# Second-layer attention in another order, earlier turns in an expert step, halved first loads, and memory keys and values in other places

## The diff under test

Six things change together.

- Start: x is loaded in two column halves, the first weight unit in two halves between them, the gains on another queue, and memory later.
- Order of units: the layer-1 unit pairs for the memory keys and values of layer 2 (two half-height units) become one unit of keys, multiplied after the memory scores of layer 1, and one of values, multiplied after the output projection of layer 1.
- The layer-2 query for memory is projected after the second block of queries and keys; the value projection is cut in two and lies between score products.
- Attention of layer 2: probabilities go unnormalised through the turn and the value product, whose result has tokens on partitions; it is multiplied by the reciprocals, then turned. Group 0 goes through before groups 1 and 2 are ready, and turns of later groups lie among other products.
- Experts: the turn after step two comes ahead of the gate product of step three, and both other engines take its result sooner.
- End: all four additions of gathered rows stand together after the last turn; the clear of the slots starts after the first-layer units are used.

```diff
-            sp.dma_start(x[:], x_in[0].rearrange("(t p) d -> p t d", p=P)).then_inc(x_loaded, 16)
+            x_half(0)
+            first = unit_view(raw[0], 4, 512)
+            sp.dma_start(first[:, 0:2], units[0][:, 0:2]).then_inc(first_landed, 16)
+            x_half(1)
+            sp.dma_start(first[:, 2:4], units[0][:, 2:4]).then_inc(weights_landed[0], 16)
...
+            for k in range(4):
+                if k % 2 == 0:
+                    pe.wait_ge(turned_lo, k // 2 + 1)
+                    if k == 0:
+                        pe.wait_ge(first_lo, 1)
+                    else:
+                        pe.wait_ge(weights_lo, 1)
+                for t in range(TB):
+                    ins = passes(bank[t][:], [a[:, k, t * P:(t + 1) * P] for a in hT], [a[:, k, :] for a in u],
+                                 k == 0, False)
...
+            def mem_keys(n, b):
+                u = unit(n, KT, MEM_W)
+                for i in range(2):
+                    for k in range(KT):
+                        ins = passes(bank[b][:, i * TOK:(i + 1) * TOK], [a[:, k, i * P:(i + 1) * P] for a in u],
+                                     [a[:, k, :] for a in mem1T], k == 0, k == KT - 1)
+                ins.then_inc(weights_used, 1)
+
+            def mem_values(n, b):
+                u = unit(n, KT, MEM_W)
+                for t in range(TB):
+                    for k in range(KT):
+                        ins = passes(bank[b][:, t * MEM_W:(t + 1) * MEM_W], [a[:, k, t * P:(t + 1) * P] for a in mem1T],
+                                     [a[:, k, :] for a in u], k == 0, k == KT - 1)
+                ins.then_inc(weights_used, 1)
...
-            pe.wait_ge(turned_lo, 12)
-            mem_kv(U_KV1, (4, 5, 6, 7))
...
             mem_scores()
+            mem_keys(U_K1, 6)
...
             finish_out(U_OUT0)
+            mem_values(U_V1, 4)
...
+            pe.wait_ge(kv_dve, 2)
             to_T(xn)
...
             chunk(U_B0, 512, (0, 1), 16)
+            chunk(U_B1, 512, (5, 6))
             mem_query(U_BQM, (2, 3))
-            chunk(U_B1, 512, (5, 6))
-            mem_scores()
-            project(U_BV, 0, KT, SKV * HD, hT, (7, 0), True, True).then_inc(weights_used, 1)
...
+            scores(0, (7, 0))
+            u = unit(U_BV, KT, SKV * HD)
+            values(0, u)
+            pe.wait_ge(sscaled, 2)
+            scores(1, (7, 0))
+            values(4, u).then_inc(weights_used, 1)
+            pe.wait_ge(sscaled, 4)
+            scores(2, (7, 0))
+            mem_turn(0)
...
+            for n in range(GROUP):
+                if n >= 2:
+                    prob_value(n - 2)
+                prob_turn(n)
+            prob_value(2)
+            prob_value(3)
             pe.wait_ge(sscaled, SH)
             start_out(U_OUT1)
-            for n in range(SH + 1):
-                if n < SH:
-                    if n % GROUP == 0:
-                        pe.wait_ge(snorm, n // GROUP + 1)
...
+            out_turn(0)
+            for n in range(GROUP, SH):
+                if n >= GROUP + 2:
+                    prob_value(n - 2)
+                prob_turn(n)
...
+            for g in range(SH // GROUP):
+                pe.wait_ge(mainT_lo, 4 + g)
+                u = unit(U_OUT1 + 1 + g, 2, D)
+                for i in range(2):
+                    ins = row_products(u, i, 2 * g + i, mT, OUT_BANKS, g == 2 and i == 1)
+                    if g == 0 and i == 0:
+                        out_turn(2)
+                ins.then_inc(weights_used, 1)
...
+                pe.wait_ge(e_act_ready, done + 3)
+                expert_turn(True)
                 pe.wait_ge(e_silu_ready, done + 3)
                 expert_gate_up(GATE_BANKS, U_STEP + 24, m, par, False)
-                pe.wait_ge(e_act_ready, done + 3)
-                expert_turn(True)
...
-            def group_norm(g):
+            def rows_normed(g):
                 dve.wait_ge(sprob, 2 * GROUP * (g + 1))
                 dve.wait_ge(ssink, g + 1)
                 den = swa[:, 2, 2 * GROUP * g:2 * GROUP * (g + 1)]
                 then(V.tensor_tensor(den, den, swa[:, 3, 2 * GROUP * g:2 * GROUP * (g + 1)], ADD))
                 then(V.reciprocal(den, den))
+                dve.wait_ge(sout, GROUP * (g + 1))
...
+                V.tensor_tensor(rows, bank[SWA_O[g]][:].rearrange("p (t i d) -> p t i d", t=TB, i=GROUP), scale,
+                                MUL).then_inc(snorm, 1)
...
                     splits(n + 8, 2, m)
                     down_lo(turns + 7, False)
-                    add_tokens(2)
-                    add_tokens(3)
+                    for i in range(2 * TB):
+                        add_tokens(i)
```

More of the change, by code:

```diff
@@ L159, in build @@
         squares_of_mem = sb_at("squares_of_mem", [P, TB, D], F32, E0 + 8192)
+        mem1T = [sb_at(f"mem1T_{h}", [P, KT, TOK], F32R, E0 + 28672 + 8192 * i) for i, h in enumerate(("hi", "lo"))]
         z = sb_at("gla_z", [P, TB, A_QM], F32, E0)
@@ L208, in build @@
         weights_landed = [sem(f"weights_landed{i}") for i in range(RING)]
+        second_rows_landed = [sem(f"second_rows_landed{g}") for g in range(SH // GROUP)]
         weights_hi, weights_lo, weights_used = sem("weights_hi"), sem("weights_lo"), sem("weights_used")
@@ L268, in build, with head_rows @@
         halves = lambda ap, c0, w: [tiles(ap, 0, 4, c0, w), tiles(ap, 4, 4, c0, w)]
[L269 to L273, removed]
+        units = halves(wa, 1536, 512) + halves(wa, 0, 512) + halves(w_mem_kv[0], 0, 512)
+        units += halves(wa, 512, 512) + halves(wa, 1024, 512) + [tiles(wa, 0, 8, A_QM, MEM_W)]
+        units += halves(wa, 2048, A_QM - 2048) + [tiles(w_mem_kv[1], 0, 8, 0, MEM_W)]
+        units += [tiles(wo[0], 2 * p, 2, 0, D) for p in OUT_PAIRS] + [tiles(w_mem_kv[1], 0, 8, MEM_W, MEM_W)]
         assert len(units) == U_FFN
         ffn_gu = [tiles(wgu, 0, 8, 0, F_STEP), tiles(wgu, 0, 8, F_DENSE, F_STEP)]
[L276 to L279, removed]
+        tail = halves(wb, 0, 512) + halves(wb, 512, 512)
+        tail += [tiles(wb, 0, 8, B_QK + SKV * HD, MEM_W), tiles(wb, 0, 8, B_QK, SKV * HD)]
+        tail += [tiles(wo[1], 2 * OUT_PAIRS[0], 2, 0, D)]
+        def head_rows(g, r):
+            a, b = (Q_PAIRS[2 * g + i][r] for i in range(2))
+            return wo[1][a * HD:(2 * b - a) * HD, :].rearrange("(k q) c -> q k c", k=2)[0:HD]
+        assert U_B0 + len(tail) + SH // GROUP == U_EXP and U_B0 + len(tail) == U_OUT1 + 1
         def unit_view(buf, nk, w):
@@ L298, in qk_pieces @@
             return [(qk[:, t, 10:11], src[:, 0:1]), (qk[:, t, 7:12:2], src[:, 1:4]), (qk[:, t, 12:16], src[:, 4:8])]
+        on_act = [0, 1, 2, 3, 4, 6, 8, 10]
+        on_dve = [n for n in range(SH) if n not in on_act]
+        sp_copies = {n: ("act", i + 1) for i, n in enumerate(on_act)}
+        sp_copies.update({n: ("dve", i + 1) for i, n in enumerate(on_dve)})
         block = ctx.enter_context(nc.Block())
@@ L574, in mem_scores, with mem_turn @@
                     ins.then_inc(mscore, 1)
[L576 to L586, removed]
+            def mem_turn(t):
+                pe.wait_ge(mnorm, 2 * layer[0] + t + 1)
+                for par in range(2):
+                    b = bank[1 + 2 * t + par]
+                    for i in range(2):
+                        for mb in range(TB):
+                            c = (2 * i + mb) * P
+                            ins = tr(b[:, c:c + P], mp[:, t, par, i, mb * P:(mb + 1) * P], ident[:])
+                    ins.then_inc(mturn, 1)
             def mem_outputs(b):
@@ L604, in seed, with row_products @@
                         mm(bank[banks[2 * t + h]][:], ident[:], x[:, t, h * 512:(h + 1) * 512], start=True, stop=False)
+            def row_products(u, i, k, st, banks, last):
+                for t in range(TB):
+                    for h in range(2):
+                        s = [a[:, k, t * P:(t + 1) * P] for a in st]
+                        ins = passes(bank[banks[2 * t + h]][:], s, [a[:, i, h * 512:(h + 1) * 512] for a in u],
+                                     False, last)
+                return ins
             def rows_product(u, k_of, st, banks, last):
                 for i in range(2):
[L609 to L613, removed]
+                    ins = row_products(u, i, k_of + i, st, banks, last and i == 1)
                 return ins
@@ L698, in _ @@
                 for i in range(2):
+                    if t == 0 and i == 1:
+                        pe.wait_ge(kv_act, 2)
                     if t == 1:
@@ L805, in _, with scores @@
                 ins.then_inc(sturn, 1)
-            mem_turn()
+            pe.wait_ge(proj_act, 9)
+            pe.wait_ge(proj_dve, 9)
+            mem_scores()
             pe.wait_ge(sturned_a, 2)
             pe.wait_ge(sturned_d, 2)
[L809 to L813, removed]
+            def scores(j, banks):
                 for par in range(2):
@@ L820, in _, with values @@
                     ins.then_inc(sscore, 1)
+            def values(k0, u):
```

(165 more changed lines are left out.)

182 lines of the change are left out of this document (81 added, 101 removed).

## The program it belongs to

```python
for i in range(2):
    h = rms_norm(x, mix_norm[i]); mem_n = rms_norm(mem, mem_norm[i])
    if i == 0:   # gated linear attention, 4 heads, chunks of 64
        q, k, v, g_lr, r, qm = split(h @ w_in_a)
        main = rms_norm(gla_chunked(q, k, v, log_sigmoid(g_lr @ gate_w + gate_b) / 16)) * silu(r)
    else:        # 12 query heads, 4 key heads of 64; window 128, a sink logit per head
        q, k, v, qm = split(h @ w_in_b)
        main = sliding_window_gqa_sinks(rope(q), rope(k), v, sinks)
    mem_out = softmax_attention(qm, mem_n @ w_mem_kv[i])      # 4 heads, 256 memory tokens
    x = x + concat(main, mem_out) @ w_out[i]
    h = rms_norm(x, ffn_norm[i])
    x = x + (swiglu(h) if i == 0 else top2_of_8_experts(h))   # dense 2816; experts 3584 each
return rms_norm(x, final_norm)
```

## Where the time went without the edit

| | |
|---|---|
| time, median of 3 | 1446.64 us (1445.11 to 1450.76) |
| the profiled execution, its own time | 1447.47 us |
| its span | 1445.8 us |
| TensorE busy | 1396.7 us, 97% |
| VectorE busy | 1118.0 us, 77% |
| ScalarE busy | 970.7 us, 67% |
| weights moved | 425.45 MB read, 305 GB/s over the span |

### One profiled run, no edit

One profiled execution on the slowest core, in us unless ns is written; L12 is line 12 of the kernel. 1 busy time (PEld: TensorE's weight loads), 2 busy tenths in 40 slices (PEclk: granted clock), 3 DMA queues, 4 the chain that ended last, 5 costly groups with the idle time before them and its releaser, 6 DMA issues.

```text
span 1445.8 us, 19332 instructions
## 1 busy us (share of the span) xinstructions
PE 1396.7 (97%) x7107; PEld 1174.9 (81%) x7107; DVE 1118.0 (77%) x925; ACT 970.7 (67%) x1217; POOL 34.0 (2%) x61
## 2 busy tenths in 40 slices
PE   6999999999988999999999999999999999999997
PEld 5896799998867887888778888887888888888785
DVE  5555654545676788888879988988988998898797
ACT  6454644434546677777768777876877877787675
POOL 2000200000000100000000000000000000000200
PEclk9999999999998999999999999999999999999999
DMA  8451775555413899999999999999999999999994
GB/s 293 164 175 40 274 276 182 182 196 175 162 43 116 325 385 379 355 393 381 358 362 393 361 379 404 370 372 373 386 366 383 392 369 374 409 358 383 399 386 149
DMA packets 147513, 441.73 MB, mean 306 GB/s; under 512 B 7296, under 2 KB 34000, under 8 KB 147440
## 3 DMA queue, kind: packets, MB, share of 16 engines
q1 hardware_dynamic: 142480, 423.22, 78.8%
q0 software_dynamic: 4672, 16.42, 2.9%
q10 hardware_dynamic: 288, 1.05, 0.2%
HBM read 425.45 MB, written 15.20 MB: 305 GB/s over the span
## 4 chain that ended last, share of the span: by engine, by line
PE 86%; DVE 5%; DMA 4%; issue 3%; ACT 2%; SPq 0%; DVEq 0%; ACTq 0%
PE bank L500 27%; PE bank L502 26%; PE bank L501 26%; DMA weights_raw<-in_exp_w_down 2%; PE bank L886 1%; DMA weights_raw<-in_exp_w_gate_up 1%; DVE weights_lo L1896 1%; ACT weights_hi L1015 1%; DMA weights_raw<-in_w_in_a 1%; ACT swa_scores L1264 0%; PE bank L928 0%; ACT mem_probs L1087 0%; PE bank L520 0%; DVE swa_scores L1703 0%; DVE weights_lo L1406 0%
## 5 line engine op out<-in xcount | busy, mean ns | idle before, releaser
L1015 ACT ACTIVATE weights_hi<-weights_raw 128x1024 fp32r<-128x1024 f32 (+1 forms) x796 | 793.8, 1054 | 279.1 <-DMA weights_raw<-in_exp_w_gate_up 180.4
L1896 DVE TENSOR_TENSOR weights_lo<-weights_raw,weights_hi 128x2048 fp32r<-128x2048 f32 x328 | 744.5, 2290 | 101.6 <-ACT weights_hi L1015 100.4
L500 PE MATMUL bank<-weights_hi,hT_hi 128*128 128x512 f32 (+2 forms) x1024 | 400.3, 391 | 12.3 <-DVE weights_lo L1406 4.6
L502 PE MATMUL bank<-weights_lo,hT_hi 128*128 128x512 f32 (+2 forms) x1024 | 396.7, 387 | 0.0
L501 PE MATMUL bank<-weights_hi,hT_lo 128*128 128x512 f32 (+2 forms) x1024 | 396.6, 387 | 0.0
L500 PE MATMUL bank<-weights_hi,mT_hi 128*128 128x512 f32 (+1 forms) x632 | 244.9, 387 | 2.5 <-DVE weights_lo L1896 1.3
L502 PE MATMUL bank<-weights_lo,mT_hi 128*128 128x512 f32 (+1 forms) x632 | 242.8, 384 | 0.0
L501 PE MATMUL bank<-weights_hi,mT_lo 128*128 128x512 f32 (+1 forms) x632 | 242.7, 384 | 0.0
L500 PEld LDWEIGHTS bank<-weights_hi,hT_hi 128*128 128x128 f32 x1024 | 193.1, 189 | 52.8 <-issue 9.5
L502 PEld LDWEIGHTS bank<-weights_lo,hT_hi 128*128 128x128 f32 x1024 | 193.0, 188 | 39.2
L501 PEld LDWEIGHTS bank<-weights_hi,hT_lo 128*128 128x128 f32 x1024 | 193.2, 189 | 37.6
(11 more groups left out here) (282 smaller groups left out, 738.3 us busy)
## 6 DMA issues: line engine op xcount, KB each, us to landing
weights_raw<-in_exp_w_gate_up SPq DMA_DIRECT2D x224, 1024.0 KB, 6.0
weights_raw<-in_exp_w_down SPq DMA_DIRECT2D x112, 1024.0 KB, 6.4
weights_raw<-in_ffn_w_gate_up SPq DMA_DIRECT2D x22, 1024.0 KB, 5.0
weights_raw<-in_ffn_w_down SPq DMA_DIRECT2D x11, 1024.0 KB, 4.7
weights_raw<-in_w_in_a SPq DMA_DIRECT2D x9, 1024.0 KB, 6.6
weights_raw<-in_w_out SPq DMA_DIRECT2D x8, 1024.0 KB, 4.8
slots<-zeros POOLq DMA_DIRECT2D x16, 512.0 KB, 12.9
weights_raw<-in_w_in_b SPq DMA_DIRECT2D x6, 1024.0 KB, 5.0
```

Source lines behind the costliest of these rows:

```text
L500: mm(psum, st[0], mv[0], start=first, stop=False)
L502: return mm(psum, st[0], mv[1], start=False, stop=last)
L1015: A(whi[n % RING][:, half], raw[n % RING][:, half], ACT.Copy).then_inc(weights_hi, 1)
L1896: V.tensor_tensor(wlo[n % RING][:], raw[n % RING][:], whi[n % RING][:].bitcast(F32), SUB).then_inc(weights_lo, 1)
```

## Forecast, written ahead of the run

TensorE's sequence and waits were taken to bound the time ahead of the experts, DMA and TensorE being nearly full in the expert stage; 4 + 8 + 15 + 1 = 28 us, from 1446.6 to about 1418 us, between 1408 and 1430 us.

## On the chip

The kernel now needs 1.0% less time.

The changed kernel took 1433.91 us (median of five, 1431.24 to 1437.25) against 1446.64 us: 12.7 us less by the medians. The ratio is 0.9895 with a 95% interval of 0.9872 to 0.9918. It is faster by about 1%, which is less than half of the forecast 28 us; 1433.91 us lies above the forecast range of 1408 to 1430 us. The profiled execution took 1431.27 us, the second fastest of the five, so the two traces differ by 16.2 us of span (1445.8 and 1429.6 us), more than the medians do.

A forecast was written before the change was run, and what follows sets the result against it.

The forecast's parts named there:

- Layer 2, forecast 15 us: Layer 2 attention: memory query and values, 5.8 us each, fill waits in 53 us of hand-overs; 15 us gained, extra costs included.
- Layer 1, forecast 8 us: Layer 1: second memory's keys and values, 11.5 us of products, move into two waits not quite wide enough; 8 us gained.
- The cost that the forecast did name: Layer 2 attention: 12 more turns and a late split of two output units cost 1 to 2 us.
- Start, forecast 4 us: Kernel start: half of x and half a unit halve the bytes ahead of the first product at 16.2 us; 4 us gained.
- Experts, forecast 1 us: Expert stage: moves forward whole; the earlier turn inside it gains at most the little idle time left, 1 us.
- The rival that the weight stream would take the saving back: Experts' weights stream in 957 instead of 932 us, 25 us more; kernel ends at about 1444 us; no separate chance given.

## Looking back

### Why the prediction was only partly right

The forecast was 1418 us: 28 us gained from four parts (start 4, layer 1 8, layer 2 15, experts 1). The medians gave 12.7 us and the two traces 16.2 us. **The main cause of the gain is that TensorE, which sets the time ahead of the experts, waits less there: 16.7 us instead of 25.6 us (the stretches less their busy time, summed). Most of the difference lies ahead of its first product (4.3 us) and in the attention of layer 2 (4.8 us). The main cause of the shortfall is that the forecast let moved products win more than the waits that they were to fill: 15 us in layer 2, whose attention held 6.3 us of waits, and 8 us in layer 1, which held 4.8 us of them behind its first product.**

**Layer 2, forecast 15 us: the step that failed most.** The forecast took the 53 us between the first products of layer 2 and the last projection as hand-overs and counted two blocks of products, 5.8 us each, as now filling waits. But TensorE was busy 47.0 of those 53.3 us before the change; its waits summed to 6.3 us (3.08, 1.10, 0.92, 0.73 and two smaller). The value projection had been a filler already: from 388.4 to 394.3 us the kernel before had TensorE fully busy with it while the rotation and the memory maxima ran. It was counted as a gain and was none. With the old attention put back in the changed kernel, attention took 50.2 us and the last projection, up to the turn of x behind it, 17.5 us; with the new one 43.7 and 19.6 us. The rebuild is worth 6.5 - 2.1 = 4.4 us. Of the 6.5 us, 4.8 us are waits removed and 1.7 us shorter work of TensorE. A head's turn and value products come round every 0.96 us instead of every 1.28 us, as these timelines show, before and after; the turns of the results, 4 for each of three groups, take some of it back:

```profile
428.16 0.55 PE L830 MATMUL bank<-ident,swa_scores 128*128 128x128 f32 x3
...
429.44 0.55 PE L830 MATMUL bank<-ident,swa_scores 128*128 128x128 f32 x3
```

```profile
415.07 0.50 PE L913 MATMUL bank<-ident,swa_scores 128*128 128x128 f32 x3
...
416.03 0.50 PE L913 MATMUL bank<-ident,swa_scores 128*128 128x128 f32 x3
```

The new attention is bound by TensorE's own products: without the seed products that add x (a row of 3.65 us) it was 3.3 us shorter. The cost that the forecast did name, a turn and a late split of output weights inside the last projection, came out at 2.1 us for 1 to 2 us.

**Layer 1, forecast 8 us: the same step failed.** Keys and values of the second memory, 11.5 us of products, were to go into waits. Between the first product and the feed-forward part lay 151.1 us before the change and 147.6 us after; TensorE waited 4.8 us of the one and 3.6 us of the other. So 1.2 us of waits were won. The other 2.3 us are busy time of the same products: in the trace before, the granted clock was at 1.2 GHz from about 111 to 114 us, which took an estimated 1.6 us (busy time times the share of the clock that was missing), and the half rate of the first products lasted 1.3 us longer. The stretch of that fall, before:

```profile
110.00:120.00 10.00, 8.61 (x54) 7.46 (x55) 6.86 (x12) 7.98 (x23) 0.00 (x0) 0.83 0.01 5
```

The changed kernel's trace had no fall behind the half rate of its first products. The traces of the two kernels with only the attention or only the experts put back had one, and 5.1 and 4.4 us of waits in that stretch, so the moves are worth about 1 us, and one trace each does not say it closer. The values show why. They were to fill the wait for the feed-forward norm. The forecast priced that gap by the norm's chain and left out that the products adding x, 3.7 us, stood in it. Only 2.4 of the values' 5.8 us were hidden; the stretch grew from 8.6 to 12.0 us. Cutting seven eighths of those products (5.0 us) won back 2.8 us. With keys and values put back together inside the changed kernel the feed-forward part began 4.6 to 7.6 us later, but that is not what the moves gained: that kernel waited 3.4 us for exponentials where the kernel before waited 1.2 us, because ScalarE's new order relies on the keys there, and it lost about 3 us to a fall of the clock.

**Start, forecast 4 us: right.** The first product came 4.3 us sooner (16.2 to 12.0 us); with the loads put back it came at 16.0 us and the feed-forward part 4.8 us later. How much of it is the halved loads and how much the other queue of the gains is open.

**Experts, forecast 1 us: right in the pair of traces**, 989.7 and 988.7 us. With the old order put back in the changed kernel that stretch took 992.1 us, counted from the turn of x, against 985 to 988 us of the six kernels with the new order and 988.9 us of the kernel before, and 3.3 us of waits for turned rows returned, so 1 us may be low. The later clear of the slots was put back in no run. The rival that the weight stream would take the saving back did not occur in full: with 4.4 and 4.8 us of the earlier gain undone (attention of before, whole first loads), the stretch took 986.3 and 985.2 us, against 987.9 us. It would have had to shrink by 4.4 and 4.8 us and shrank by 1.6 and 2.7 us, within the 3 us by which the six differ, so a part is not excluded. The forecast priced this rival from 932 and 957 us of streaming; the stage itself took 989.7 and 988.7 us.

**The sum of the parts.** Start 4.3, layer 1 about 1, layer 2 4.4 and experts 1 us make about 11 us. The two traces show 16.2 us, and the medians 12.7 us.

**The clock, not in the forecast.** It makes up most of what the traces show beyond those 11 us: 2.9 us in the attention, where identical products with identical waits took 53.1 us at 0.94 and 50.2 us at 1.00, and 1.6 us in layer 1. (The mean granted clocks, 0.989 before and 0.994 after, would give 7 us, but about 3 us of that is the half rate at the start, which only the trace before has in its clock column.) The new attention showed no fall in any of its six traces: five of them took 43.7 us each, and the sixth, short of the seed products, 40.4 us. The old attention had one in one of its two traces. That the rebuild prevents it is thus possible and not shown. In layer 1 the changed kernel's own trace had no fall from 80 to 100 us, while the four others with the same code up to there had one. Busy time by stretch, the changed kernel, then the one with the attention of before, equal up to there:

```profile
80.00:100.00 20.00, 19.52 (x160) 18.79 (x158) 13.28 (x21) 13.51 (x29) 0.00 (x0) 1.00 0.52 172
```

```profile
80.00:100.00 20.00, 17.65 (x130) 16.93 (x130) 11.94 (x19) 11.68 (x21) 0.00 (x0) 0.91 0.51 174
```

The feed-forward part began at 159.6 and 162.6 us in these two. So the trace after was a lucky draw, 2.6 us under the kernel's median, and that before lay 0.8 us over its own, which is why the traces differ by more than the medians. The Trainium skill, page "TensorE: Matmul & The Clock Gate", section "Part 1: The HAM clock gate", says that the array is slowed when idle and released by activity, and that the same kernel can have different numbers of slow products from run to run; the traces agree, with 50.2 and 53.1 us for the same products. The Trainium skill, page "Perfetto Trace Analysis", section "Identifying the Most-Contended Engine", warns that the share of matmul busy time does not tell how near a kernel is to its roofline; no run here measures the roofline, but the busy share read 97% before and after, while the time fell by 12.7 us. What the idle remainder did tell, stretch by stretch, is how much a filler could win.

### What to carry to other kernels

Before counting a filler, subtract TensorE's busy time from the stretch, at the clock of that stretch: the difference, not the length of the hand-overs, is the most that filling its waits can win there, and work that already stands in the gap (here seeds of 3.7 us and a value projection of 5.8 us) has taken its part. Here that bound was 6.3 us in layer 2 and 4.8 us in layer 1. Beyond it only shorter work, or the same work at a higher clock, helps. And where a gain of a few parts in a thousand is looked for, compare several traces of stretches with equal code first: here such stretches differed by 3 us in two places. A run that undoes one of several intertwined moves measures a third kernel, not the old one: compare its waits with those of the kernel before.

### What the runs showed of the hardware

- After the same wait of 3.08 us, with the same products ahead of it (a value projection and eight turns, together 6.9 us without a pause), TensorE went on at 2.4 GHz in one execution and at 1.2 GHz in another: eight turns in 1.06 and in 1.94 us. In the second the granted clock fell while TensorE still waited (0.78 from 397 to 398 us), stayed at 0.50 for six more microseconds of full work and was 1.00 again from 405 us. The fall cost 2.9 us. A wait of a few us can thus be followed by a loss almost as long as itself, but not in every execution; one trace each does not show what decides it.
- In all eight traces the first products of 512 columns ran at half rate, 0.43 us apart against 0.23 us later, for 3.5 to 5.7 us, also in the six where the granted clock column read 1.00 meanwhile. Spacing of equal products tells the clock there, the column does not.
- The product of a float32 seed is dear: four products of an identity and 512 columns of x (eight records) took 3.4 to 3.7 us in all, as long as fifteen split products of 512 columns, which begin 0.23 us apart.
